# Eight whole output-projection visits in attention, and first projection units begun on six of eight chunks

### What is the reference?

```python
shift1, scale1, gate1, shift2, scale2, gate2 = split(silu(cond) @ w_ada + b_ada, 6)
h = rmsnorm(x, n1) * (1 + scale1) + shift1
xf, q, k, v = split(h @ w_in, [256, 1024, 1792])        # 256 + 3 * 768 columns
q, k = rmsnorm(q per 64 dims), rmsnorm(k per 64 dims)   # rope on the samples alone
k_all, v_all = k, v                                     # samples: plus 512 cached keys and values
a = softmax(q1 k1) - lam * softmax(q2 k2)               # 6 heads, two halves of 64
o = rmsnorm(a @ v_all, subg) * (1 - lam_init)
mix = concat([real(fftn(xf over positions and channels)), o]) @ w_out
x = x + gate1 * mix
h2 = rmsnorm(x, n2) * (1 + scale2) + shift2
g = conv3(h2 @ w_gate)                                  # d_ff = 2816
x = x + gate2 * ((silu(g) * (h2 @ w_up)) @ w_down)
```

### What does the change do?

Three things change. The prompt's output projection has 8 visits of 8 matmuls in place of 16 visits of 4, and so 8 residual additions on VectorE in place of 16. The first part of w_ada is handled by quarters of its columns: both its matmuls, the modulation, and the chunks of h that a quarter makes possible; the first four projection units take chunks 0 to 5 after the third quarter, and chunks 6 and 7 after the fourth. Units 4 and 5 have banks of their own (6 and 7). The DMA order is changed to match, and the squares of block 1 are taken up to one unit later.

```diff
-        pj_banks = (2, 4, 0, 1)
+        pj_banks = (2, 4, 0, 1, 6, 7)
+        def pj_bank(u):
+            return pj_banks[u] if u < 6 else (0, 1, 2, 4)[(u - 6) % 4]
...
-        sq1_at = [(2, 0, 5), (2, 1, 6), (2, 2, 7), (2, 3, 7)]
+        sq1_at = [(2, 0, 6), (2, 1, 7), (2, 2, 7), (2, 3, 7)]
         rstd1_at = {8: 2}
-        xn1_at = {8: (2, 0, 1), 9: (2, 1, 2), 10: (2, 2, 3), 11: (2, 3, 4)}
+        xn1_at = {8: (2, 0, 1), 9: (2, 1, 2), 11: (2, 2, 3), 12: (2, 3, 4)}
...
-                    if r >= op_from and len(op_at) < 16 and len(op_at) <= len(ada_at):
+                    if r >= op_from and len(op_at) < 8 and 2 * len(op_at) <= len(ada_at):
                         visit = [("op", len(op_at), pairs[n % 3][0])]
...
-            ada_part(1, wa0[0:4], d_wa0[0:4], 6)
-            ada_part(0, wa0[4:8], d_wa0[4:8], 7)
+            def ada_columns(q):
+                if q > 0:
+                    h.wait_ge(ada_ev, 2 * q)
+                for slot, bk in ((q, 6), (4 + q, 7)):
+                    h.wait_ge(d_wa0[slot], 16)
+                    for c2 in range(2):
                         for k in range(8):
+                            ins = h.matmul(bank(bk, 2, 2 * (2 * q + c2)), wa0[slot][:, k, c2 * 128:(c2 + 1) * 128], sT[:, k, :], start=(k == 0), stop=(k == 7))
                     ins.then_inc(ada_mm, 1)
...
+            for q in range(4):
+                ada_columns(q)
+                if q == 2:
+                    h.wait_ge(d_win[0], 16)
+                    h.wait_ge(ln1_ok, 2)
+                if 2 <= q < 3:
+                    for u in range(4):
+                        project_columns(u, 0 if q == 2 else 2 * q, 2 * q + 2)
...
+                project_columns(u, 6 if u < 4 else 0, 8).then_inc(pj_mm, 1)
...
             def half_out_proj(o_, bk):
-                m, part = o_ // 2, o_ % 2
+                m = o_
...
-                for k in range(4 * part, 4 * part + 4):
-                    ins = h.matmul(bank(bk), wout[:, k, m * 128:(m + 1) * 128], mixed(k, 2), start=(k % 4 == 0), stop=(k % 4 == 3))
+                for k in range(8):
+                    ins = h.matmul(bank(bk), wout[:, k, m * 128:(m + 1) * 128], mixed(k, 2), start=(k == 0), stop=(k == 7))
...
+            for q in range(4):
+                ada_mods(q)
+                h.wait_ge(s_G, q + 1)
+                h_on_dve(0, q)
+                h_on_dve(1, q)
...
             for qq in range(4):
                 h.dma_start(out=wa0[qq], in_=w_ada[4 + qq]).then_inc(d_wa0[qq], 16)
-            for qq in range(4):
                 h.dma_start(out=wa0[4 + qq], in_=w_ada[qq]).then_inc(d_wa0[4 + qq], 16)
-            h.dma_start(out=win_slots[0][:, :, 256:512], in_=w_in[0][:, :, 256:512]).then_inc(d_win[0], 16)
+                if qq == 2:
+                    h.dma_start(out=win_slots[0][:, :, 256:512], in_=w_in[0][:, :, 256:512]).then_inc(d_win[0], 16)
+            h.dma_start(out=win_slots[0][:, :, 0:256], in_=w_in[0][:, :, 0:256]).then_inc(d_win0b, 16)
             h.dma_start(out=ropeT, in_=c_rope).then_inc(d_rope, 16)
-            h.dma_start(out=win_slots[0][:, :, 0:256], in_=w_in[0][:, :, 0:256]).then_inc(d_win0b, 16)
+            h.dma_start(out=win_slots[1][:, :, 0:256], in_=w_in[1][:, :, 0:256]).then_inc(d_win[1], 16)
             for q in range(4):
                 h.dma_start(out=x[1][:, 2 * q:2 * q + 2, :], in_=xT[:, 1, 2 * q:2 * q + 2, :]).then_inc(d_x[1][q], 16)
-            h.dma_start(out=win_slots[1][:, :, 0:256], in_=w_in[1][:, :, 0:256]).then_inc(d_win[1], 16)
```

More of the change, by code:

```diff
@@ L261, in kst_unit, with bank_user @@
             return order.index((8 + hh, 2))
-        pj_banks = (2, 4, 0, 1)
+        pj_banks = (2, 4, 0, 1, 6, 7)
+        def pj_bank(u):
+            return pj_banks[u] if u < 6 else (0, 1, 2, 4)[(u - 6) % 4]
+        def bank_user(u):
+            return max([v for v in range(u) if pj_bank(v) == pj_bank(u)] + [-1])
         first_unit = [min(u for u in range(NU) if order[u][1] == b) for b in n1_blocks]
@@ L268, in h_count @@
         def h_count(parts, i, k):
-            return sum(len(p) for p in parts[:i]) + sum(1 for c_ in parts[i] if c_ <= k)
+            made = [(b_, c_) for q in range(4) for b_ in range(2) for c_ in parts[b_] if c_ // 2 == q] + [(2, c_) for c_ in parts[2]]
+            return 1 + max(n for n, (b_, c_) in enumerate(made) if b_ == i and c_ <= k)
         def ss1_bank(i):
             return (0, 1, 6)[i]
-        sq1_at = [(2, 0, 5), (2, 1, 6), (2, 2, 7), (2, 3, 7)]
+        sq1_at = [(2, 0, 6), (2, 1, 7), (2, 2, 7), (2, 3, 7)]
         rstd1_at = {8: 2}
-        xn1_at = {8: (2, 0, 1), 9: (2, 1, 2), 10: (2, 2, 3), 11: (2, 3, 4)}
+        xn1_at = {8: (2, 0, 1), 9: (2, 1, 2), 11: (2, 2, 3), 12: (2, 3, 4)}
         T_UH = 18
@@ L350, in build_nc @@
                         ada_at.append((r, pairs[n % 3][1]))
-                    elif r >= op_from and len(op_at) < 16:
+                    elif r >= op_from and len(op_at) < 8:
                         visit = [("op", len(op_at), pairs[n % 3][0])]
@@ L381, in build_nc @@
         late = waiting + [NG - 1]
-        assert len(late) <= 2 and len(ada_at) == 16 and len(op_at) == 16 and len(f_at) == 10
+        assert len(late) <= 2 and len(ada_at) == 16 and len(op_at) == 8 and len(f_at) == 10
         for g in late:
@@ L393, in build_nc @@
                            + [(tr_at[g][0] + 0.2, "mix", g) for g in range(NG) if g not in late]
-                           + [(op_at[o_][0] + 0.2, "x1", o_) for o_ in range(16)]
+                           + [(op_at[o_][0] + 0.2, "x1", o_) for o_ in range(8)]
                            + [(f_at[f][0] + 0.2, f[0], f[1]) for f in fourier]
@@ L402, in build_nc @@
                             + [(f_at["f2", 1][0] + 0.9, "xr", 2)]
-                            + [(op_at[2 * m + 1][0] + 1.5, "x1sq", m) for m in range(8)]
+                            + [(op_at[m][0] + 1.5, "x1sq", m) for m in range(8)]
                             + [(unit_round[u_p] + 2.1 + f, "gux", f) for f in range(NX)])
@@ L492, in pe_program @@
         def pe_program(h):
-            def ada_part(j, slots, landed, bk):
-                for qq in range(4):
-                    h.wait_ge(landed[qq], 16)
+            def ada_columns(q):
[3 more added lines that the diff above has]
+                    h.wait_ge(d_wa0[slot], 16)
                     for c2 in range(2):
-                        c = 2 * qq + c2
                         for k in range(8):
-                            ins = h.matmul(bank(bk, 2, 2 * c), slots[qq][:, k, c2 * 128:(c2 + 1) * 128], sT[:, k, :], start=(k == 0), stop=(k == 7))
+                            ins = h.matmul(bank(bk, 2, 2 * (2 * q + c2)), wa0[slot][:, k, c2 * 128:(c2 + 1) * 128], sT[:, k, :], start=(k == 0), stop=(k == 7))
                     ins.then_inc(ada_mm, 1)
             def sumsq1(i, q):
-                if i == 2:
-                    h.wait_ge(ada_ev, 2)
+                if i == 2 and q == 0:
+                    h.wait_ge(xf_cp, 1)
                 h.wait_ge(sq1_ok, 4 * i + q + 1)
@@ L514, in pe_program, with project_columns @@
                     sumsq1(i, q)
-            ada_part(1, wa0[0:4], d_wa0[0:4], 6)
-            ada_part(0, wa0[4:8], d_wa0[4:8], 7)
+            def project_columns(u, k0, k1):
+                m, b = order[u]
+                g, mc = m // 4, m % 4
+                for k in range(k0, k1):
+                    if u in first_unit:
+                        i = first_unit.index(u)
+                        if k in h_dve[i]:
+                            h.wait_ge(h_d, h_count(h_dve, i, k))
+                        else:
+                            h.wait_ge(h_a, h_count(h_act, i, k))
+                    ins = h.matmul(bank(pj_bank(u)), win_slots[g][:, k, mc * 128:(mc + 1) * 128], hT[:, k, b * 512:(b + 1) * 512],
+                                   start=(k == 0), stop=(k == 7))
+                return ins
+            for q in range(4):
[6 more added lines that the diff above has]
+                        project_columns(u, 0 if q == 2 else 2 * q, 2 * q + 2)
             def project(u):
@@ L526, in project @@
                     h.wait_ge(d_win1b, 16)
[L527 to L542, removed]
+                v = bank_user(u)
+                if v >= 0 and order[v][0] < 2:
+                    h.wait_ge(xf_cp, xf_no[v] + 1)
+                if v >= 0 and order[v][0] >= 2:
+                    h.wait_ge(qn_ok, qk_no[v] + 1)
+                if u == 4:
+                    h.wait_ge(ada_ev, 8)
+                project_columns(u, 6 if u < 4 else 0, 8).then_inc(pj_mm, 1)
             def mean_square(u):
@@ L666, in pair_free @@
                         else:
-                            h.wait_ge(ada_ev, 2 + k + 1)
+                            h.wait_ge(ada_ev, 8 + k + 1)
             def ada_quarter(n, bk):
@@ L743, in early_up @@
                 if f == 0:
-                    h.wait_ge(x1_ok, 32)
+                    h.wait_ge(x1_ok, 24)
                 for k in range(8):
```

(58 more changed lines are left out.)

### What does the profiler show before the change?

How to read it: one execution, slowest core, us unless ns; L and a number is a source line. 1 busy time by engine, 2 the same in 40 slices (tenths; PEclk the granted TensorE clock), 3 DMA queues, 4 the chain that set the end, 5 groups by cost and what they waited for, 6 DMA issues and landing times.

```text
span 742.5 us, 13815 instructions; the slowest of 8 cores (735.3 to 742.5 us)
## 1 busy us (share of the span) xinstructions
PE 675.8 (91%) x4752; PEld 349.1 (47%) x4810; DVE 387.4 (52%) x714; ACT 351.1 (47%) x452; POOL 138.7 (19%) x186
## 2 busy tenths in 40 slices
PE   1429799999998899999999999999999999999998
PEld 0114344544665666767544444444444444444443
DVE  0253745667588865656687655555565545111111
ACT  1426745666878998999555432333323232000000
POOL 6002135656211322321131001101110000000000
PEclk9999999999999999999999999999999999999999
DMA  8999921700799143531259313233322222311111
GB/s 214 170 195 224 192 60 36 135 16 15 129 218 239 14 76 58 80 65 31 114 79 172 77 30 48 40 55 57 58 43 43 40 40 40 95 57 57 57 57 57
DMA packets 29603, 64.69 MB, mean 87 GB/s; under 512 B 5344, under 2 KB 12896, under 8 KB 28384
## 3 DMA queue, kind: packets, MB, share of 16 engines
q0 software_dynamic: 20640, 50.34, 37.8%
q1 hardware_dynamic: 8896, 13.46, 5.3%
HBM read 93.15 MB, written 9.44 MB: 138 GB/s over the span
## 4 chain that ended last, share of the span: by engine, by line
PE 78%; DVE 8%; DMA 6%; issue 4%; ACT 3%; POOL 1%; DVEq 0%; ACTq 0%; POOLq 0%
PE ps_all L883 15%; PE ps_all L845 14%; PE ps_all L834 14%; PE ps_all L540 9%; PE ps_all L727 9%; DMA arena<-w_ada 6%; PE ps_all L706 5%; PE ps_all L622 3%; PE ps_all L793 2%; PE ps_all L690 2%; PE ps_all L620 1%; ACT arena L1017 1%; DVE arena L1313 1%; PE ps_all L549 1%; DVE arena L1124 1%
## 5 line engine op out<-in xcount | busy, mean ns | idle before, releaser
L1017 ACT ACTIVATE arena<-ps_all 128x1024 bf16<-128x1024 f32 x156 | 149.9, 1028 | 19.0 <-PE ps_all L707 18.3
L883 PE MATMUL ps_all<-arena 128*128 128x512 bf16 x518 | 113.6, 379 | 0.5
L845 PE MATMUL ps_all<-arena 128*128 128x512 bf16 x496 | 111.8, 379 | 1.2 <-DVE arena L1391 0.8
L834 PE MATMUL ps_all<-arena 128*128 128x512 bf16 x492 | 111.6, 379 | 1.4 <-DVE arena L1326 0.7
L727 PE MATMUL ps_all<-arena 128*128 128x129 bf16 x1248 | 90.9, 220 | 0.7 <-issue 0.2
L540 PE MATMUL ps_all<-arena 128*128 128x512 bf16 x330 | 82.5, 394 | 4.8 <-DVE arena L1124 4.3
L727 PEld LDWEIGHTS ps_all<-arena 128*128 128x128 bf16 x1248 | 71.6, 97 | 24.2 <-issue 22.6
L883 PEld LDWEIGHTS ps_all<-arena 128*128 128x128 bf16 x528 | 51.6, 98 | 62.4 <-issue 0.3
L845 PEld LDWEIGHTS ps_all<-arena 128*128 128x128 bf16 x504 | 49.3, 98 | 60.4 <-issue 1.2
L834 PEld LDWEIGHTS ps_all<-arena 128*128 128x128 bf16 x504 | 49.3, 98 | 60.4 <-issue 1.2
L1071 ACT ACTIVATE arena<-arena 128x1536 f32<-128x1536 f32 (+1 forms) x22 | 31.3, 1424 | 84.4 <-DVE arena L1394 75.6
(11 more groups left out here) (154 smaller groups left out, 802.4 us busy)
## 6 DMA issues: line engine op xcount, KB each, us to landing
arena<-w_ada POOLq DMA_DIRECT2D x24, 512.0 KB, 11.5
arena<-xT POOLq DMA_DIRECT2D x3, 2048.0 KB, 11.8
yT<-arena SPq DMA_DIRECT2D x24, 256.0 KB, 2.0
arena<-w_gate POOLq DMA_DIRECT2D x22, 256.0 KB, 4.0
arena<-w_up POOLq DMA_DIRECT2D x22, 256.0 KB, 4.8
arena<-w_down POOLq DMA_DIRECT2D x8, 704.0 KB, 8.1
arena<-xT POOLq DMA_DIRECT2D x8, 512.0 KB, 36.5
arena<-w_in POOLq DMA_DIRECT2D x3, 1024.0 KB, 35.1
```

The costliest lines, as they stand in the source:

```text
L834: ins = h.matmul(bank(ffn_bank(f, b)), wg(f)[:, k, :], hT[:, k, b * 512:(b + 1) * 512], start=(k == 0), stop=(k == 7))
L845: ins = h.matmul(bank(ffn_bank(f, 3 + b)), wu(f)[:, k, :], hT[:, k, b * 512:(b + 1) * 512], start=(k == 0), stop=(k == 7))
L883: ins = h.matmul(bank(down_bank(j)), wd[d_][:, f, :], uT[:, f, b * 512:(b + 1) * 512], start=(f == 0), stop=(f == NFC - 1))
L1017: h.activation(out=E.rearrange("p c n -> p (c n)"), in_=ps_all[:, pr[0] * 512: pr[0] * 512 + 1024], func=AF.Exp, scale=0.125).then_inc(e_o ...
```

### How fast was the old version?

| what | before |
|---|---|
| median of 3 timed runs (range) | 743.28 us (742.61 to 748.05) |
| profiled execution, its own time | 743.58 us |
| span of the slowest core | 742.5 us |
| TensorE (PE) busy | 675.8 us, 91% |
| VectorE (DVE) busy | 387.4 us, 52% |
| ScalarE (ACT) busy | 351.1 us, 47% |
| GpSimd (POOL) busy | 138.7 us, 19% |
| Exp of the scores, L1017 | 156 instructions, 149.9 us |
| DMA share, 54 to 90 us and 90 to 130 us | 1.09 and 0.23 |
| PE busy, 310 to 330 us | 19.89 of 20 us |
| ACT busy, 310 to 330 us | 18.32 of 20 us |

### What happened to the run time?

The kernel needs nearly the same time, 0.31% more.

The changed kernel takes 745.1 us (median of 19 runs) against 743.2 us for the kernel before (19 runs). The ratio is 1.0031 with a 95% interval of 1.0017 to 1.0045: slower by 0.3%. (A few executions in which one die was disturbed are left out of every ratio here.)

What follows compares the result with a forecast made beforehand. It took the head to wait for weights and block 1 of x, and attention to be nearly balanced between TensorE and ScalarE. 743.3 - 2.5 (head) + 4.5 (attention) gave about 745 us; forecast 745.0 us, range 739.5 to 748.5 us.

Steps and rivals of the forecast that it cites:

- the whole visits: Attention: each output-projection visit of 8 matmuls costs about 4.1 us instead of 3.2 us; net cost in this stage +4.5 us.
- a pair of rounds: Attention: three score units beside a half visit take TensorE 2.2 plus 0.95 us against 2.9 us of Exp, nearly balanced.
- the ring of Exp buffers: Attention: buffering smooths long visits; with most of the early units' 8 us kept, 737 us; no separate chance given.
- two terms: Head gains 2.5 us, attention loses 4.5 us; added to 743.3 us they give about 745 us.
- eight long pairs: Attention: eight visits of 8 matmuls cost about 4.1 us instead of 3.2 us each, +7 us in total.
- eight half visits leave: Attention: eight slots of three score units lose their filler, 2.9 us by ScalarE instead of 3.2 us, -2.5 us in total.
- the head's lead of 8 us: Head: the first four projection units finish near 56.5 us instead of 64 us; about 2.5 us of this remains later.
- block 1 of x: Head: its transfers land near 72 us, not by 69.3 us; its squares, in ScalarE's order, leave about 2.5 us of gain.
- The later landing: Head: the last w_ada pair lands about 3 us later, near 52 us, behind one w_in half moved ahead.
- the short units: Head: after w_ada lands near 52 us, eight short pieces finish the first four projection units near 56.5 us.
- Off the path: VectorE: eight fewer residual additions, claimed not to affect the kernel's time.

### Why was the prediction right in its sum and wrong on the way to it?

The kernel got 0.3% slower, 745.1 us after 743.2 us; 745.0 us had been forecast.

**Main cause, as forecast: the whole visits.** The stretch of attention from the first output-projection matmul to the last Exp takes 91.1 us instead of 87.8 us. With the 16 half visits put back and all else of the change kept, it takes 87.7 us and the kernel 0.9986 of the time before; with the whole visits alone on the old kernel it takes 90.9 us and the kernel 1.0042. The forecast priced a pair of rounds by its longer engine: three score units need 2.9 us of Exp, and TensorE 3.2 us with a half visit but 4.1 us with a whole one, and nothing is carried to the next pair. Its direction and its reason hold. ScalarE waited 6.9 us for scores in this part of attention before and 12.6 us after; TensorE waited for ScalarE 0.8 us before and 3.3 us after (2.4 us on the other seven cores).

**Nothing is carried over, and this was tried.** The strongest objection had been that the ring of Exp buffers smooths the long visits. Spread evenly over the whole stretch, the same eight visits still cost: 91.6 us, with ScalarE idle for 1.01 us behind a lone visit. Cut in two around the scores of their round, they gave 92.2 us, and 92.0 us when also spread. What helps is the old form, 4 matmuls in one round and the other 4 in a later one, so that no pair of rounds holds more than about 0.9 us of them. The reason read from the code is that TensorE can score only into three PSUM pairs, one of which the visit itself takes, and that its program is fixed: no more than two units are scored per round. No kernel with more pairs was tried, nor one whose visits use a bank outside the three pairs, so that part is argued and not shown. The half visits also come with 16 residual additions on VectorE in place of 8; no run changed these alone, but TensorE waited for none of them in this stretch, with either form of the visits.

**The sum was near because two terms were both too large.** The head was to give 2.5 us and the visits to cost 4.5 us. Each part alone, on the kernel's time: the new head gives 0.14%, 1.0 us (0.1 to 2.0 us), and the whole visits cost 0.42%, 3.1 us (1.9 to 4.3 us). The two errors of about 1.5 us cancel, and that is luck.

**Size of the visits.** Forecast: +7 us for eight long pairs and -2.5 us where eight half visits leave, together +4.5 us; the stretch grew by 3.4 us. On the changed kernel's core 5, two output-projection visits two rounds apart start 4.30 us apart (272.83 and 277.13 us); before, on the same core, the distance was 3.30 us (287.10 and 290.40 us). That alone would be 8 us, so what the lighter rounds give back must be near 4.6 us, not 2.5 us. Where ScalarE runs unhindered it is faster than was reckoned: 14 Exps in 12.94 us, 0.92 us each and not 0.96 us. Part of the difference is open.

**The step that missed: the head's lead of 8 us never arose.** The forecast had the last w_ada transfer land 3 us later, near 52 us, the first four units end near 56.5 us instead of 64 us, and block 1 of x, with its later transfers and its squares in ScalarE's order, take all but 2.5 us of that lead. The later landing came true: 51.0 us instead of 48.4 us. The rest did not. By the medians over the eight cores (from the starts of the weight loads) the fifth unit starts at 60.0 us instead of 62.7 us, so the lead was 2.7 us from the start. The forecast gave the short units 4.5 us from the landing of the last w_ada transfer; they took 9.2 us (median over the cores): 3.8 us until the first short unit starts, and 5.4 us for four units of two matmuls each. Before, it was 13.5 us from the landing to the fifth unit. From there on the lead is kept: from the fifth unit to the first Exp are 120.5 us before and 119.8 us after, and attention begins 182.9 - 180.6 = 2.3 us earlier. The new head takes six of the eight matmuls of each of the first four units before the last w_ada quarter; over the five profiled kernels with these early matmuls the median first Exp is at 181.2 us, and over the two with the old head at 182.6 us, so about 1.5 us is a better figure.

A unit of only two matmuls is not short, because TensorE's program has the mean square of the unit before behind it, and that waits for ScalarE. The timeline of ScalarE in the changed kernel, core 2; L968 is the square of a unit, L975 and L977 its Ln and Exp:

```profile
57.13 0.69 ACT L975 ACTIVATE arena<-ps_all,epsc 128x512 f32<-128x512 f32 x1
57.91 0.63 ACT L977 ACTIVATE arena<-arena 128x512 f32<-128x512 f32 x1
58.45 0.58 ACT L968 ACTIVATE arena<-ps_all 128x512 bf16<-128x512 f32 x1
58.92 0.68 ACT L975 ACTIVATE arena<-ps_all,epsc 128x512 f32<-128x512 f32 x1
```

From one Ln to the next are 1.79 us, and TensorE's mean squares (L572) wait for them:

```profile
56.87 0.85 PE L537 MATMUL ps_all<-arena 128*128 128x512 bf16 x2
57.96 0.59 PE L572 MATMUL ps_all<-arena,cbf 128*128 128x512 bf16 x1 [0.24 <-ACT arena L975]
58.34 1.06 PE L537 MATMUL ps_all<-arena 128*128 128x512 bf16 x2
59.75 0.59 PE L572 MATMUL ps_all<-arena,cbf 128*128 128x512 bf16 x1 [0.35 <-ACT arena L975]
60.13 3.62 PE L537 MATMUL ps_all<-arena 128*128 128x512 bf16 x8
```

The fourth unit ends near 59.4 us on this core. What the early matmuls are worth: with the first four units taken whole behind the last w_ada quarter, the first Exp is at 183.1 us instead of 181.2 us and the kernel at 747.7 us instead of 745.1 us. Part of that is a w_ada landing 1.4 us later in that profile, so 1 to 2 us; quarters and DMA order without the early matmuls give nothing (first Exp at 183.1 us, with the old head at 182.6 us). That the mean squares' place sets the pace is read from the waits; moving them was not tried.

Block 1 of x took nothing from the median, but it is now close to the path. Its transfers land at 70.3 us instead of 68.3 us, and its squares waited for them on one core of eight (0.2 us), and on 11 of 32 in the four other kernels with the early matmuls; in three kernels without them none of 24 waited. The seven cores that waited 0.7 us or more took 121.0 to 121.7 us from the fifth unit to the first Exp, not 119.8 us.

**Off the path, as forecast:** VectorE has eight residual additions fewer, 385.0 us busy and not 387.4 us, which nothing waits for.

### What carries over to other kernels?

When side work is slipped into a loop that two engines share through a few buffers, price each turn of the loop by the longer engine, turn by turn; an average over the stage can say that the work fits when it doesn't. Cut such work so finely that each turn stays near balance: here 8 visits with half the residual additions lost 3.4 us against 16 of half the size. And work brought forward is worth only what the next engine in the chain can take: ask which engine paces the first results before counting the matmuls saved, and what lands later because its data was moved ahead.

### What did the runs show of the hardware that was not expected?

The granted clock and the distance of the matmuls tell where TensorE ran at which of its two levels, and the change moves the slow part. Before, after 4 us of idle time, the projection matmuls of core 5 started 0.43 us apart until 59 us, and 0.22 us apart from then on; the first 16 took 6.37 us:

```profile
53.51 6.37 PE L540 MATMUL ps_all<-arena 128*128 128x512 bf16 x16 [4.05 <-DVE arena L1124]
```

The granted clock in the profile is 1.00 over these same 6 us, so here the distances, and not the clock's records, show the lower of the two levels. By the medians over the cores some 10 matmuls were slow like this, all behind the last w_ada transfer. In the changed kernel about as many slow ones come while w_ada still arrives, and 4 or 5 behind it, where TensorE has idled for 1.4 us (core 5) or 1.7 us (core 2) and then several times for some tenths of a us.

Core 2 of the changed kernel is the exception. There the granted clock was 0.51 from 57.0 to 63.4 us, and the first whole unit took 3.41 us for 8 matmuls, 0.426 us each, against 1.73 us (0.216 us each) at the full clock; the mean granted clock is 0.72 from 54 to 66 us and 1.00 from 66 to 78 us. The Trainium skill, "TensorE: Matmul & The Clock Gate", section "Wait — 56ns, not 53.3ns?", gives a start-to-start distance of 426.7 ns for 512 columns at 1.2 GHz and 215.7 ns at 2.4 GHz; the trace agrees with both. This core lost up to 1.7 us in that one unit, which the others did not (on core 5 its 8 matmuls took 1.89 us). It needed 121.7 us from the fifth unit to the first Exp where the median is 119.8 us, and it is the slowest core of this profile.
